# Attention to output projection without a fence, k tile 3 last, and the third head group's norm by columns inside attention's last units

## The chip, the cores and the metric

One core of a Trainium2 chip runs the whole program. The metric is the device time of one execution in microseconds; given is the median of three runs. PE is TensorE, DVE VectorE, ACT ScalarE, POOL GpSimd, SP the engine that issues the DMAs.

## The reference, cut to what matters

Two layers over 1024 tokens of width 1024. In each, three groups of attention heads write 1024 columns (A: 512, B: 256, C: 256), C's output is normalised per head, and one projection with w_out and the residual follow; then a gated MLP.

```python
def rmsnorm(x, g):
    xf = x.astype(jnp.float32)
    y = xf * lax.rsqrt(jnp.mean(xf * xf, axis=-1, keepdims=True) + EPS)
    return (y * g.astype(jnp.float32)).astype(x.dtype)
...
    o = from_blocks(lax.map(block, (to_blocks(q), pos.reshape(S // Q_BLOCK, Q_BLOCK))))
    o = rmsnorm(o, subln) * (1.0 - lam_init)
    return o.reshape(B, S, N_HEADS_C * -                meet(sp, l, 1)
...
+                sp.wait_ge(scores_done, (l + 1) * NS)
+                settle(sp)
                 for t in range(KT):
                     sp.dma_start(xT[:, t, :], x_d[t]).then_inc(x_back[t], 16)
+                sp.wait_ge(c_normed, l * 2 + 2)
                 load_down(0)
...
+                def sum_c():
+
+                    for c in range(2):
+                        pool.tensor_tensor(prob1a[:, c, :], xgh[:, 6 + c, :].bitcast(F32), xgl[:, 6 + c, :].bitcast(F32), ALU.add).then_inc(c_summed, 1)
+
                 def pool_unit(x, prev, nx, after):
+                    if x["k"] == NU - 2:
+                        sum_c()
...
+                        if x["k"] == NU - 1 and s < 2:
+                            act.wait_ge(c_summed, l * 2 + s + 1)
+                            act.activation(prob1b[:, s, :], prob1a[:, s, :], ACT.Square).then_inc(c_squared, 1)
+                        if x["k"] == NU - 1 and s == 5:
+                            act.wait_ge(c_stat, l * 2 + 2)
+                            act.activation(croot[:, :], ps[:, 2, 0:4 * TT], ACT.Sqrt, bias=eps, scale=1.0 / HD).then_inc(c_root, 1)
+                        if x["k"] == NU - 1 and s >= 6:
+                            c = s - 6
+                            act.wait_ge(c_inverted, l + 1)
+                            act.activation(crep[c].rearrange("p (m n) -> p m n", n=HD), cinv[:, 2 * TT * c:2 * TT * (c + 1)].unsqueeze(2).to_broadcast([P, 2 * TT, HD]),
+                                           ACT.Copy).then_inc(c_repeated, 1)
...
                 copy_part(last)
+                for c in range(2):
+                    act.wait_ge(c_normed, l * 2 + c + 1)
+                    act.activation(xgh[:, 6 + c, :], prob1b[:, c, :], ACT.Copy).then_inc(c_hi, 1)
                 hi_mix(last)
-                meet(act, l, 1)
...
+                        if x["k"] == NU - 1 and s == 5:
+                            dve.wait_ge(c_root, l + 1)
+                            dve.reciprocal(cinv[:, :], croot[:, :]).then_inc(c_inverted, 1)
...
+                    dve.scalar_tensor_tensor(two(prob1b[:, c, :]), two(prob1a[:, c, :]), small[:, 5:6], ps[:, 2 * c:2 * c + 2, :],
+                                             ALU.mult, ALU.mult).then_inc(c_normed, 1)
...
                 run_units(dve_unit, dve, step, after_first=mix_weight)
+                scale_c(0)
+                scale_c(1)
                 sum_output(unit(NU - 1))
-                meet(dve, l, 1)
...
+                lo_c(0)
+                lo_c(1)
...
+                def sum_squares_c(c):
+
+                    pe.wait_ge(c_squared, l * 2 + c + 1)
+                    for m in range(TT):
+                        o = 2 * (c * TT + m)
+                        ins = pe.matmul(ps[:, 2, o:o + 2], prob1b[:, c, m * P:(m + 1) * P], blk[:, 0:P:HD], start=True, stop=True)
+                    ins.then_inc(c_stat, 1)
+
+                def spread_c(c):
+
+                    pe.wait_ge(c_repeated, l * 2 + c + 1)
+                    for m in range(TT):
+                        ins = pe.transpose(ps[:, 2 * c + m // 4, m % 4 * P:(m % 4 + 1) * P], crep[c][:, m * P:(m + 1) * P], ident)
+                    ins.then_inc(c_spread, 1)
...
+                        if x["k"] == NU - 1 and s in (2, 3):
+                            sum_squares_c(s - 2)
...
                     value_product(unit(NU - 1), s)
-                meet(pe, l, 1)
...
+                    if s < 7:
+                        spread_c(s - 5)
+
+                def out_tile(t):
...
+                    pe.wait_ge(up_lo, l * (KT + FT) + t + 1)
+                    if t < 2:
+                        pe.wait_ge(c_normed, l * 2 + t + 1)
+                    else:
+                        pe.wait_ge(x_final, l * KT + KT + t - 1)
+                    for n, k in enumerate(OUT_ORDER):
+                        if t == 0 and n == 0:
+                            pe.wait_ge(mix_lo, l * NU + NU - 4 + MIX_CREDIT)
+                        if t == 0 and k >= 6:
+                            pe.wait_ge(c_lo, l * 2 + k - 5)
+                        if t == 0 and k == 3:
+                            pe.wait_ge(mix_lo, l * NU + NU + MIX_CREDIT)
                         ins = three(outs, wslot(w0h, t % 2)[:, k * P:(k + 1) * P], wslot(w0l, t % 2)[:, k * P:(k + 1) * P],
-                                    xgh[:, k, :], xgl[:, k, :], k == 0, k == KT - 1)
...
+                                    xgh[:, k, :], xgl[:, k, :], n == 0, n == KT - 1)
                     ins.then_inc(op_done, 1)
_V)
...
        x = x + jnp.concatenate([o_a, o_b, o_c], axis=-1) @ w_out[l]
        h = rmsnorm(x, norm_ffn[l])
        x = x + conv_gated_mlp(h, w_up[l], conv_w[l], conv_b[l], w_down[l])
```

## The kernel before, in words

Activations are kept transposed: 8 tiles of 128 channels by 1024 tokens. A product takes each operand as a high and a low part (`xgh`, `xgl` for activations, `w0h`, `w0l` for weights: ACT copies the high part, POOL or DVE subtracts it) and adds three matmuls, weights high on x high, low on high, high on low, for two halves of 512 tokens. A layer is a loop body written for each engine on its own; within an engine instructions go in order, and semaphores (`wait_ge`, `then_inc`) tie the engines. A few times per layer all five meet at a fence (`meet`, line 248): each drains, counts up `fence` and waits for the others.

Attention is 32 units, two halves of 512 queries for each of 16 heads, in the order B, C, A (`run_units`, line 387; unit 31 is the last, and heads 6 and 7 of A, units 28 to 31, fill the activation tile 3). A unit has eight steps s. In step s PE transposes four blocks of the probability map (line 1564), ACT copies them out (`pth`, line 920), DVE takes the low part (`ptl`, line 1255), and PE multiplies them with the values (lines 1545 and 1546), trailing by three steps (`LAG`). In step 6 PE transposes the reciprocal sums (line 1577), which ACT copies as `nrm` (line 894). The end of a unit for A heads is a tail over four engines: ACT copies one half of the sums (`osum`, line 903), DVE adds the other (line 1243), POOL scales by `nrm` (line 656), ACT writes the high part into `xgh` (line 908), POOL the low part into `xgl` (line 662). It runs one unit late, so the last unit's tail stands behind all units. C's heads write tiles 6 and 7, long before the A heads are through.

Then comes a fence, and behind it C's norm, over the tiles 6 and 7 as they are stored, channels by tokens: DVE adds high and low (line 1269), ACT squares (line 966), PE sums the squares over each head's 64 channels with a matrix of ones, which also repeats the sum over these channels (line 1606), ACT takes roots of all 128x1024 (line 969), DVE their reciprocals (line 1272) and the product with the gain (line 1273), ACT and DVE write the parts back (lines 972 and 1276). PE fills the time with the projection's first two output tiles, k tiles 0 to 5, with the sums between, and goes on with k tiles 6 and 7 once `c_lo` counts. Tiles 2 to 7 follow whole. Output tile t uses two PSUM banks, 2(t%2) and the next; ACT and POOL (lines 936 and 689) prepare its weights in slot t%2, after tile t-2 has released it; DVE adds the residual (line 1282) from `xT`, which SP loads back from DRAM behind the fence (line 592), followed by the first block of w_down (line 589) and the blocks of w_out (line 562).

## Time and profile before

| | us |
|---|---|
| median of three runs | 3072.34 |
| lowest and highest | 3071.37, 3073.06 |
| profiled execution, own time | 3072.32 |
| its span | 3070.5 |
| PE busy | 2919.4 |
| DVE busy | 2052.6 |
| ACT busy | 1325.1 |
| POOL busy | 475.8 |

The span runs from the first to the last instruction of the profiled execution; its own time has 1.8 us around it. Busy times overlap between engines. In the profile's rows the first figure is the start in us from the start of the span, the second the duration; in brackets stands how long the engine had been idle before and what released it.

### The profile page before, as it was taken

What the parts mean: (1) busy time and instruction counts of PE and PEld (TensorE: products, weight loads), DVE (VectorE), ACT (ScalarE), POOL (GpSimd) and SP (SyncE); (2) the same over time, 40 slices, a digit from 0 to 9 for tenths busy, and PEclk for the clock granted to TensorE, in tenths of its full rate; (3) what the DMA queues carried; (4) which work ended last, traced back from release to release, by engine and by line L of the source; (5) the groups of instructions that cost most, each with busy time, mean ns of one, the idle gap of its engine ahead of it and who ended that gap; (6) DMA issues with size and microseconds to landing.
All of it is one profiled execution on the core that took longest, in us unless ns stands there. A gap on an engine that the chain in (4) does not pass through costs nothing.

```text
span 3070.5 us, 39796 instructions
## 1 busy us (share of the span) xinstructions
PE 2919.4 (95%) x13464; PEld 2324.3 (76%) x13464; DVE 2052.6 (67%) x2321; ACT 1325.1 (43%) x1819; POOL 475.8 (15%) x243
## 2 busy tenths in 40 slices
PE   6999889998999999999999998899899999999997
PEld 5777656886778888888877785578677888888885
DVE  5877887993266556556668888879716565565556
ACT  3236787992331222222333387889623222222223
POOL 3121232222300000000131023312141000000002
PEclk8999999999999999999999999999999999999998
DMA  5354333323111211111135533334212111111112
GB/s 183 135 184 124 76 79 66 86 59 105 47 55 42 69 41 45 51 41 41 39 130 201 170 85 71 75 78 93 90 42 69 42 55 41 41 55 55 41 41 66
DMA packets 236927, 238.61 MB, mean 78 GB/s; under 512 B 59440, under 2 KB 199664, under 8 KB 236784
## 3 DMA queue, kind: packets, MB, share of 16 engines
q1 hardware_dynamic: 236784, 236.80, 27.1%
q8 instruction: 77, 1.26, 0.2%
q14 instruction: 66, 0.54, 0.1%
HBM read 185.91 MB, written 50.86 MB: 77 GB/s over the span
## 4 chain that ended last, share of the span: by engine, by line
PE 71%; issue 14%; DVE 9%; POOL 3%; ACT 2%; DMA 1%; ACTq 0%; SPq 0%; DVEq 0%; POOLq 0%
PE ps L1648 28%; PE ps L1663 15%; PE ps L1507 8%; PE ps L1564 6%; PE ps L1417 4%; PE ps L1545 3%; PE ps L1546 3%; PE ps L1541 2%; DVE ps L1153 2%; PE ps L1633 2%; POOL w0l L639 2%; DVE r L1138 1%; DVE prob L1222 1%; POOL rstd L628 1%; PE ps L1577 1%
## 5 line engine op out<-in xcount | busy, mean ns | idle before, releaser
L1507 PE MATMUL ps<-stack 128*128 128x512 f32 (+1 forms) x1152 | 354.2, 425 | 29.3 <-ACT prob L858 17.8
L1335 DVE TENSOR_TENSOR xT<-ps,xT 128x512 f32<-128x512 f32 x352 | 241.0, 690 | 204.0 <-PE ps L1663 203.7
L1564 PEld LDWEIGHTS ps<-cst,prob 128*128 128x128 f32 x2048 | 255.2, 142 | 116.3 <-issue 43.7
L1564 PE MATMUL ps<-cst,prob 128*128 128x128 f32 x2048 | 312.2, 275 | 31.2 <-DVE prob L1222 27.4
L639 POOL TENSOR_TENSOR w0l<-wraw,w0h 128x1024 fp32r<-128x1024 f32 x32 | 80.4, 2517 | 1601.5 <-ACT w0h L757 1601.5
L1507 PEld LDWEIGHTS ps<-stack 128*128 128x128 f32 (+1 forms) x1152 | 208.8, 191 | 137.7 <-ACT prob L858 53.2
L858 ACT ACTIVATE prob<-ps,nmx 128x1024 f32<-128x1024 f32 x256 | 284.4, 1111 | 21.3 <-PE ps L1564 11.3
L1300 DVE SCALAR_TENSOR_TENSOR cv<-u,vec,cv 128x1024 f32<-128x1024 f32 x176 | 225.8, 1283 | 90.8 <-ACT cv L993 80.4
L1255 DVE TENSOR_TENSOR ptl<-ps,pth 128x512 fp32r<-128x512 f32 x384 | 258.9, 684 | 40.5 <-ACT pth L920 37.1
L1005 ACT ACTIVATE ah<-cv 128x1024 fp32r<-128x1024 f32 x44 | 46.7, 1061 | 536.9 <-DVE cv L1313 536.9
L1648 PE MATMUL ps<-xgh,w0h 128*128 128x512 f32 x704 | 274.0, 389 | 2.6 <-ACT sq L985 2.6
L1156 DVE TENSOR_REDUCE nmx<-ps 128x1 f32<-128x1024 f32 x192 | 233.8, 1218 | 63.0 <-PE ps L1507 61.2
L1648 PE MATMUL ps<-xgl,w0h 128*128 128x512 f32 x704 | 273.9, 389 | 0.0
L1648 PE MATMUL ps<-xgh,w0l 128*128 128x512 f32 x704 | 273.9, 389 | 0.0
L1417 PE MATMUL ps<-xgh,w0h 128*128 128x512 f32 x736 | 241.1, 410 | 30.3 <-POOLq L251 11.3
L993 ACT ACTIVATE cv<-u,vec 128x1024 f32<-128x1024 f32 x88 | 109.7, 1246 | 352.3 <-DVE u L1294 351.8
L920 ACT ACTIVATE pth<-ps 128x512 fp32r<-128x512 f32 x384 | 228.5, 596 | 64.2 <-PE ps L1564 54.6
L1648 PE MATMUL ps<-xgh,w1h 128*128 128x512 f32 x640 | 250.4, 391 | 4.3 <-DVE u L1294 4.3
L1648 PE MATMUL ps<-xgl,w1h 128*128 128x512 f32 x640 | 250.4, 391 | 0.0
L1648 PE MATMUL ps<-xgh,w1l 128*128 128x512 f32 x640 | 250.1, 391 | 0.0
L1663 PE MATMUL ps<-ah,dnh 128*128 128x512 f32 x640 | 249.2, 389 | 0.0
L1663 PE MATMUL ps<-ah,dnl 128*128 128x512 f32 x640 | 249.0, 389 | 0.0
(210 smaller groups left out, 5707.0 us busy)
## 6 DMA issues: line engine op xcount, KB each, us to landing
wraw<-in_w_up SPq DMA_DIRECT2D x88, 512.0 KB, 4.7
draw<-in_w_down SPq DMA_DIRECT2D x22, 1024.0 KB, 4.9
wraw<-in_w_in SPq DMA_DIRECT2D x33, 512.0 KB, 3.9
stack<-ka_d SPq DMA_DIRECT2D x64, 256.0 KB, 5.7
vst<-v_d SPq DMA_DIRECT2D x48, 256.0 KB, 3.8
x_d<-xT SPq DMA_DIRECT2D x2, 4096.0 KB, 17.8
wraw<-in_w_out SPq DMA_DIRECT2D x16, 512.0 KB, 6.2
stack<-qc_d SPq DMA_DIRECT2D x64, 128.0 KB, 3.6
```

The costliest lines, as they stand in the source:

```text
L639: pool.tensor_tensor(wslot(w0l, it % 2), w, wslot(w0h, it % 2).bitcast(F32), ALU.subtract).then_inc(w_lo, 1)
L858: act.activation(two(dst), score_banks(i), ACT.Exp, bias=nmx[:, b, i:i + 1], scale=scale, accum_out=rsum[:, b, i:i + 1]).then_inc(exp_done, 1)
L920: act.activation((ptf if x["group"] == "C" else pth)[:, s % NPT, :], ps[:, 4 + s % 2, :], ACT.Copy).then_inc(pt_hi, 1)
L1156: dve.tensor_reduce(nmx[:, b, i:i + 1], src, AX.XY, ALU.max, negate=True).then_inc(max_done, 1)
L1255: dve.tensor_tensor(ptl[:, s % NPT, :], ps[:, 4 + s % 2, :], pth[:, s % NPT, :].bitcast(F32), ALU.subtract).then_inc(pt_lo, 1)
L1300: return dve.scalar_tensor_tensor(cv[:, c, :], u[:, c, k:k + T], vec[:, bass.ds(f + (V_CONV + 2 * k * FT + c * FT), 1)], cv[:, c, :], ALU. ...
L1335: ins = dve.tensor_tensor(xs, ps[:, 4 + j % 4, :], xs, ALU.add)
L1417: ins = pe.matmul(outs[b], a, x_[:, b * HALF:(b + 1) * HALF], start=start and n == 0, stop=stop and n == 2)
L1507: ins = pe.matmul(score_banks(i)[:, kh, :], st[q][0:rows, c0:c0 + P], st[k][0:rows, kh * HALF:(kh + 1) * HALF], start=n == 0, stop=n == le ...
L1564: ins = pe.transpose(ps[:, 4 + s % 2, m * P:(m + 1) * P], prob[:, b, m, s * P:(s + 1) * P], ident)
L1648: ins = pe.matmul(ps[:, base + 2 * c + b, :], a[:, o:o + P], x_[:, k, b * HALF:(b + 1) * HALF], start=k == 0 and n == 0, stop=k == KT - 1 ...
L1663: ins = pe.matmul(ps[:, 4 + j % 4, :], a[:, f, t * P:(t + 1) * P], x_[:, slot + f, b * HALF:(b + 1) * HALF], start=n == 0, stop=n == 5)
```

## The change

The fence between attention and the projection goes, on all five engines. C's norm moves ahead of attention's end and is done by columns:

- POOL adds high and low of the tiles 6 and 7 into `prob1a` at the start of its part of unit 30.
- ACT squares them into `prob1b` in steps 0 and 1 of unit 31.
- PE sums the squares in steps 2 and 3, now with a block of 128 tokens of the squares as weights and two columns of ones as the moving operand: the sums come out tokens by heads, 128x32 for both tiles.
- In step 5 ACT takes 128x32 roots, DVE their reciprocals. In steps 6 and 7 ACT repeats each 64 times into `ptf` (`crep`); PE transposes that back to channels by tokens into PSUM banks 0 to 3, behind the value products of steps 5 and 6.
- DVE multiplies from PSUM (`scale_c`), ACT copies the high parts, DVE subtracts (`lo_c`), now around the last unit's tail: on DVE the two multiplies stand ahead of its `osum`, on ACT the two copies ahead of the last head's `xgh`.
- The projection runs output tile by output tile, k tiles in the order 0 1 2 4 5 6 7 3. Tiles 0 and 1 wait for the norm's multiply, which reads their banks; k tiles 6 and 7 of tile 0 wait for `c_lo`, k tile 3 for the last unit's `mix_lo`.
- SP loads x back once all scores are done, and waits for the norm before the w_down block, since that lands where `prob1a` lay.

```diff
-                meet(sp, l, 1)
...
+                sp.wait_ge(scores_done, (l + 1) * NS)
+                settle(sp)
                 for t in range(KT):
                     sp.dma_start(xT[:, t, :], x_d[t]).then_inc(x_back[t], 16)
+                sp.wait_ge(c_normed, l * 2 + 2)
                 load_down(0)
...
+                def sum_c():
+
+                    for c in range(2):
+                        pool.tensor_tensor(prob1a[:, c, :], xgh[:, 6 + c, :].bitcast(F32), xgl[:, 6 + c, :].bitcast(F32), ALU.add).then_inc(c_summed, 1)
+
                 def pool_unit(x, prev, nx, after):
+                    if x["k"] == NU - 2:
+                        sum_c()
...
+                        if x["k"] == NU - 1 and s < 2:
+                            act.wait_ge(c_summed, l * 2 + s + 1)
+                            act.activation(prob1b[:, s, :], prob1a[:, s, :], ACT.Square).then_inc(c_squared, 1)
+                        if x["k"] == NU - 1 and s == 5:
+                            act.wait_ge(c_stat, l * 2 + 2)
+                            act.activation(croot[:, :], ps[:, 2, 0:4 * TT], ACT.Sqrt, bias=eps, scale=1.0 / HD).then_inc(c_root, 1)
+                        if x["k"] == NU - 1 and s >= 6:
+                            c = s - 6
+                            act.wait_ge(c_inverted, l + 1)
+                            act.activation(crep[c].rearrange("p (m n) -> p m n", n=HD), cinv[:, 2 * TT * c:2 * TT * (c + 1)].unsqueeze(2).to_broadcast([P, 2 * TT, HD]),
+                                           ACT.Copy).then_inc(c_repeated, 1)
...
                 copy_part(last)
+                for c in range(2):
+                    act.wait_ge(c_normed, l * 2 + c + 1)
+                    act.activation(xgh[:, 6 + c, :], prob1b[:, c, :], ACT.Copy).then_inc(c_hi, 1)
                 hi_mix(last)
-                meet(act, l, 1)
...
+                        if x["k"] == NU - 1 and s == 5:
+                            dve.wait_ge(c_root, l + 1)
+                            dve.reciprocal(cinv[:, :], croot[:, :]).then_inc(c_inverted, 1)
...
+                    dve.scalar_tensor_tensor(two(prob1b[:, c, :]), two(prob1a[:, c, :]), small[:, 5:6], ps[:, 2 * c:2 * c + 2, :],
+                                             ALU.mult, ALU.mult).then_inc(c_normed, 1)
...
                 run_units(dve_unit, dve, step, after_first=mix_weight)
+                scale_c(0)
+                scale_c(1)
                 sum_output(unit(NU - 1))
-                meet(dve, l, 1)
...
+                lo_c(0)
+                lo_c(1)
...
+                def sum_squares_c(c):
+
+                    pe.wait_ge(c_squared, l * 2 + c + 1)
+                    for m in range(TT):
+                        o = 2 * (c * TT + m)
+                        ins = pe.matmul(ps[:, 2, o:o + 2], prob1b[:, c, m * P:(m + 1) * P], blk[:, 0:P:HD], start=True, stop=True)
+                    ins.then_inc(c_stat, 1)
+
+                def spread_c(c):
+
+                    pe.wait_ge(c_repeated, l * 2 + c + 1)
+                    for m in range(TT):
+                        ins = pe.transpose(ps[:, 2 * c + m // 4, m % 4 * P:(m % 4 + 1) * P], crep[c][:, m * P:(m + 1) * P], ident)
+                    ins.then_inc(c_spread, 1)
...
+                        if x["k"] == NU - 1 and s in (2, 3):
+                            sum_squares_c(s - 2)
...
                     value_product(unit(NU - 1), s)
-                meet(pe, l, 1)
...
+                    if s < 7:
+                        spread_c(s - 5)
+
+                def out_tile(t):
...
+                    pe.wait_ge(up_lo, l * (KT + FT) + t + 1)
+                    if t < 2:
+                        pe.wait_ge(c_normed, l * 2 + t + 1)
+                    else:
+                        pe.wait_ge(x_final, l * KT + KT + t - 1)
+                    for n, k in enumerate(OUT_ORDER):
+                        if t == 0 and n == 0:
+                            pe.wait_ge(mix_lo, l * NU + NU - 4 + MIX_CREDIT)
+                        if t == 0 and k >= 6:
+                            pe.wait_ge(c_lo, l * 2 + k - 5)
+                        if t == 0 and k == 3:
+                            pe.wait_ge(mix_lo, l * NU + NU + MIX_CREDIT)
                         ins = three(outs, wslot(w0h, t % 2)[:, k * P:(k + 1) * P], wslot(w0l, t % 2)[:, k * P:(k + 1) * P],
-                                    xgh[:, k, :], xgl[:, k, :], k == 0, k == KT - 1)
...
+                                    xgh[:, k, :], xgl[:, k, :], n == 0, n == KT - 1)
                     ins.then_inc(op_done, 1)
```

On PE, the end of unit 31, before (L1545 and L1546 are the value products of steps 6 and 7, L1417 the projection's matmuls):

```order
L1544 REGISTER_ALU
L1545 MATMUL ps<-pth,vst 128x512
L1546 MATMUL ps<-ptl,vst 128x512
L1544 REGISTER_ALU
L1545 MATMUL ps<-pth,vst 128x512
L1546 MATMUL ps<-ptl,vst 128x512
L252 REGISTER_ALU
L1600 ISA
L1417 MATMUL ps<-xgh,w0h 128x512 x2
L1417 MATMUL ps<-xgh,w0l 128x512 x2
L1417 MATMUL ps<-xgl,w0h 128x512 x2
```

and with the change, from step 5's product on, where these lines are L1567, L1568 and L1439:

```order
L1568 MATMUL ps<-ptl,vst 128x512
L1582 MATMUL ps<-cst,ptf 128x128 x8
L1566 REGISTER_ALU
L1567 MATMUL ps<-pth,vst 128x512
L1568 MATMUL ps<-ptl,vst 128x512
L1582 MATMUL ps<-cst,ptf 128x128 x8
L1566 REGISTER_ALU
L1567 MATMUL ps<-pth,vst 128x512
L1568 MATMUL ps<-ptl,vst 128x512
L1632 ISA
L1639 REGISTER_ALU
L1439 MATMUL ps<-xgh,w0h 128x512 x2
```

Two groups of eight transposes (L1582) stand between the last three value products, the squares' sums (L1606) are no longer between the projection's matmuls, and the wait at the fence (L252) is gone.

On ACT, from step 5's copy of unit 31 (L920) on, before:

```order
L920 ACTIVATE pth<-ps 128x512
L918 REGISTER_ALU
L920 ACTIVATE pth<-ps 128x512
L893 REGISTER_ALU
L894 ACTIVATE nrm<-ps 128x512
L918 REGISTER_ALU
L920 ACTIVATE pth<-ps 128x512
L908 ACTIVATE xgh<-osum 64x512
L902 REGISTER_ALU
L903 ACTIVATE osum<-ps 64x512
L906 REGISTER_ALU
L908 ACTIVATE xgh<-osum 64x512
```

and with the change, where that copy is L932:

```order
L932 ACTIVATE pth<-ps 128x512
L946 ACT_TABLE_LOAD
L946 ACTIVATE croot<-ps,cst 128x32
L930 REGISTER_ALU
L932 ACTIVATE pth<-ps 128x512
L905 REGISTER_ALU
L906 ACTIVATE nrm<-ps 128x512
L950 ACTIVATE ptf<-cinv 128x1024
L930 REGISTER_ALU
L932 ACTIVATE pth<-ps 128x512
L920 ACTIVATE xgh<-osum 64x512
L950 ACTIVATE ptf<-cinv 128x1024
```

The load of the Sqrt table and the root, now of 128x32, stand between the copies of steps 5 and 6, the two repeats (L950) among the copies of steps 6 and 7; behind these rows come the last head's `osum` (L915), the two high parts of C (L968) and the last head's `xgh` (L920).

## Rows read from the trace of the kernel before

**Rows 1.** The page, busy us, share of the span, instructions of each engine.

```profile
PE 2919.4 (95%) x13464; PEld 2324.3 (76%) x13464; DVE 2052.6 (67%) x2321; ACT 1325.1 (43%) x1819; POOL 475.8 (15%) x243
```

**Rows 2.** Stretches: us, busy us (rows) by engine, PEclk, DMA share, GB/s.

```profile
698.40:704.00 5.60, 0.02 (x1) 0.03 (x1) 0.81 (x2) 1.22 (x2) 2.98 (x3) 0.84 0.00 0
704.00:710.60 6.60, 6.60 (x19) 5.23 (x20) 2.24 (x2) 3.40 (x3) 0.00 (x0) 0.62 0.85 312
...
730.50:739.70 9.20, 8.48 (x24) 6.39 (x24) 3.11 (x5) 2.74 (x3) 2.40 (x1) 0.68 0.00 0
```

**Rows 3.** Timeline, PE: start, us, line, out<-in, count, idle before and releaser.

```profile
372.55 1.11 PE L1564 MATMUL ps<-cst,prob 128*128 128x128 f32 x4 [3.08 <-DVE prob L1222]
...
392.55 0.65 PE L1564 MATMUL ps<-cst,prob 128*128 128x128 f32 x4 [1.36 <-DVE prob L1222]
...
703.98 1.21 PE L1417 MATMUL ps<-xgh,w0h 128*128 128x512 f32 x2 [5.67 <-POOLq L251]
...
710.57 3.59 PE L1606 MATMUL ps<-cv,cst 128*128 128x512 f32 x8
713.60 1.02 PE L1417 MATMUL ps<-xgh,w0h 128*128 128x512 f32 x2
...
730.47 1.22 PE L1417 MATMUL ps<-xgh,w0h 128*128 128x512 f32 x2 [4.03 <-DVE xgl L1276]
...
739.73 0.72 PE L1417 MATMUL ps<-xgh,w0h 128*128 128x512 f32 x2 [0.74 <-POOL w0l L689]
...
2202.37 1.22 PE L1417 MATMUL ps<-xgh,w0h 128*128 128x512 f32 x2 [5.67 <-POOLq L251]
```

**Rows 4.** Timeline, POOL's last row of attention, then DVE's in both layers.

```profile
702.42 1.26 POOL L662 TENSOR_TENSOR xgl<-osum,xgh 64x512 fp32r<-64x512 f32 x1 [0.80 <-ACT xgh L908]
...
721.42 6.55 DVE L1272 RECIPROCAL cv<-cv 128x1024 f32<-128x1024 f32 x1
...
729.20 2.43 DVE L1276 TENSOR_TENSOR xgl<-cv,xgh 128x1024 fp32r<-128x1024 f32 x2
...
2249.35 1.22 DVE L1282 TENSOR_TENSOR xT<-ps,xT 128x1024 f32<-128x1024 f32 x1 [10.69 <-PE ps L1417]
2260.23 1.22 DVE L1282 TENSOR_TENSOR xT<-ps,xT 128x1024 f32<-128x1024 f32 x1 [9.66 <-PE ps L1417]
```

**Rows 5.** Timeline, POOL, in unit 30 and in the projection.

```profile
683.56 1.28 POOL L656 TENSOR_TENSOR osum<-osum,nrm 64x512 f32<-64x512 f32 x1 [5.17 <-DVE osum L1243]
...
742.57 2.40 POOL L715 TENSOR_TENSOR rstd<-rstd,sq 128x1024 f32<-128x1024 f32 x1
```

**Rows 6.** Timeline, ACT, in unit 31 and behind the fence.

```profile
688.07 0.59 ACT L920 ACTIVATE pth<-ps 128x512 fp32r<-128x512 f32 x1
...
705.19 2.13 ACT L966 ACTIVATE cv<-u 128x1024 f32<-128x1024 f32 x2 [2.91 <-DVE u L1269]
```

**Rows 7.** Stretches at the end (the narrow ones PE alone), then its weight loads.

```profile
3044.70:3048.40 3.70, 3.58 (x16) 3.49 (x16) 0.00 (x0) 1.32 (x2) 0.00 (x0) 0.50 0.00 0
...
3053.00:3054.00 1.00, 1.00 (x6) 0.50 0.00 1
3054.00:3055.00 1.00, 0.84 (x8) 0.99 0.91 282
...
3054.77 0.86 PEld L1695 LDWEIGHTS ps<-cst,z 128*128 128x128 f32 x8 [0.37 <-ACT z L1037]
```

**Rows 8.** Timeline, ACT, a table load and the operation behind it.

```profile
225.74 1.28 ACT L877 ACT_TABLE_LOAD   x1
227.04 0.20 ACT L877 ACTIVATE small<-small 128x2 f32<-128x2 f32 x1
```

**Rows 9.** DVE's line 1395, count, min/median/max ns, first and last start.

```profile
L1395 DVE TENSOR_TENSOR e<-ps,r x4: 1223/1224/1226, 3051.8 to 3058.4; 128x1024 f32<-128x1024 f32 x4
```

**Rows 10.** DMA issues of 703 to 740: count, KB each, median us to landing.

```profile
xT<-x_d SPq DMA_DIRECT2D x8, 512.0 KB, 6.7
wraw<-in_w_out SPq DMA_DIRECT2D x3, 512.0 KB, 13.8
```

More of the change, by code:

```diff
@@ L381, in own_items @@
             return y["items"] - ahead(y) if y else 0
+        crep = [ptf[:, 2 * c:2 * c + 2, :].rearrange("p m n -> p (m n)") for c in range(2)]
         def second_map(q):
@@ L1263, in _ @@
                 run_units(dve_unit, dve, step, after_first=mix_weight)
+                scale_c(0)
+                scale_c(1)
                 sum_output(unit(NU - 1))
-                meet(dve, l, 1)
-                for c in range(2):
-                    dve.tensor_tensor(u[:, c, 0:T], xgh[:, 6 + c, :].bitcast(F32), xgl[:, 6 + c, :].bitcast(F32), ALU.add).then_inc(c_summed, 1)
-                for c in range(2):
-                    dve.wait_ge(c_root, l * 2 + c + 1)
-                    step(dve.reciprocal(cv[:, c, :], cv[:, c, :]))
-                    dve.scalar_tensor_tensor(cv[:, c, :], u[:, c, 0:T], small[:, 5:6], cv[:, c, :], ALU.mult, ALU.mult).then_inc(c_normed, 1)
-                for c in range(2):
-                    dve.wait_ge(c_hi, l * 2 + c + 1)
-                    dve.tensor_tensor(xgl[:, 6 + c, :], cv[:, c, :], xgh[:, 6 + c, :].bitcast(F32), ALU.subtract).then_inc(c_lo, 1)
+                lo_c(0)
+                lo_c(1)
                 step(dve.memset(u[:, :, 0:1], 0.0))
@@ L1614, in _ @@
                     ins.then_inc(op_done, 1)
-                for t in range(2, KT):
-                    pe.wait_ge(up_lo, l * (KT + FT) + t + 1)
-                    pe.wait_ge(x_final, l * KT + KT + t - 1)
-                    out_terms(t, 0, KT).then_inc(op_done, 1)
+                for t in range(KT):
+                    out_tile(t)
                 def up(f, par):
@@ L1684, in _ @@
                 pe.drain().then_inc(fence, 1)
[L1685 removed]
+            pe.wait_ge(fence, L * 5 + 5)
             for m in range(TT):
```

54 lines of the change are left out of this document (16 added, 38 removed).

## The prediction

> **What bounds the kernel now.** Start with the page's busy shares: TensorE (PE) is busy 95% of the span [rows 1], so only a stretch where PE stands still, runs at the lower clock or does avoidable work can pay. The granted clock by stretch finds such a place behind attention in the first layer [rows 2]: PE is idle (0.02 us busy of 5.60), restarts at a mean of 0.62, and restarts again at 0.68 after 730.5. Next, PE's own rows [rows 3]: the projection's first matmul starts at 703.98 after 5.67 us idle; the squares' sums, 8 rows, run from 710.57 to 713.60; then 4.03 us idle until DVE's xgl; and tile 2 (the third of eight) starts at 739.73, 0.74 us late, held by the split of its weights. The second layer shows the same 5.67 at 2202.37.
>
> What PE waits for in those gaps stands in the other engines' rows [rows 4]: until 703.68 (702.42 + 1.26) the tail of the last A head, which ends with POOL's xgl; then the C norm, with two reciprocals of 6.55 us in a row on DVE, the second only at 721.42.
>
> A tile is 24 pairs of matmuls. Two neighbouring tiles' adds on DVE start at 2249.35 and 2260.23 [rows 4], so at the full clock (2.4 GHz) a tile takes 10.88 and a k tile 1.36. The 35.75 us from 703.98 to 739.73 thus hold 2 x 10.88 = 21.76 of tile work, 3.03 of squares' sums, 4.03 + 0.74 = 4.77 of idle time, and 6.19 that remains: the price of two restarts at the lower clock.
>
> **The change, part by part.** I follow the first layer; times are on its trace's axis.
>
> *POOL's sums.* Two adds of 128x1024, at 2.40 each (a row of the same shape) 4.80 us, go ahead of POOL's scaling for unit 29, which starts at 683.56 after 5.17 us without work [rows 5]. They fit with 0.4 to spare; if they took twice as long, ACT's copy of that head would come some 2 us late. Cost: nothing.
>
> *ACT's squares.* The copy of step 0 runs from 688.07 for 0.59; behind it comes a square of 1.06 (two took 2.13) [rows 6], and after step 1's copy another, so the copy of step 2 starts at 691.15.
>
> *PE's sums by columns.* 8 matmuls with two moving columns for each tile, in steps 2 and 3. The trace has the like at its end: 8 matmuls with one column are 16 rows, 3.49 us of weight loads at a granted clock of 0.50 [rows 7]. At the full clock I take half, 1.75 a group; 16 rows at the pace of the closing transposes (eight in 0.86) would be 1.72. Bounds: 3.49, and 0.86 should a matmul be one row. Group one 690.4 to 692.15, step 3 to 693.05, group two to 694.8, then steps 4 and 5 back to back; step 6 waits for its ptl until 696.9; the product of step 5 (value products trail by three) ends at 699.6.
>
> *Root and reciprocal.* ACT copies step 5 at 696.4, loads the Sqrt table from 697.0 to 698.3 (1.28), takes the root of 128x32 in 0.3 (a 128x2 took 0.20) [rows 8], and DVE the reciprocal in 0.35 (in proportion to 6.55 for 1024, with 0.15 on top). ScalarE's next operation starts 0.02 after a table load: 225.74 + 1.28, then 227.04 [rows 8]. The Trainium skill (ScalarE: Activation LUTs, What ACT_TABLE_LOAD costs) adds a flush and puts a switch at 2.66 us; by that the time would be 2 x 1.38 = 2.8 us above mine; these rows disagree.
>
> *Repeat and spread.* ACT: step 6's copy, nrm, the first repeat 699.5 to 700.6, step 7's copy, a head's copy, the second repeat 701.6 to 702.65, at 1.06 each like a square. No row shows ACT reading one element 64 times. A gain isn't to be had, since as many elements are written; above I allow twice, 2.1. I take 1.06, since DVE's 128x1024 with a repeated operand takes 1.224 [rows 9] and one without 1.22 [rows 4]. PE: 8 transposes in 0.86 [rows 7], 700.6 to 701.5; step 6's product; 8 more 702.65 to 703.5; the last product to 704.1. So **tile 0 starts at 704.1**, where it started at 703.98: the fence's 5.67 us are paid out again inside a longer last unit.
>
> *What no longer stands in the tiles.* DVE's first norm multiply (about 1.3) ends near 703.1, so tile 0's wait for it is over. The k tiles 0, 1, 2, 4, 5 cover 6.8 us, to 710.9. Behind the second multiply (704.9) come DVE's osum (705.7) and the two xgl subtractions of 1.22 [rows 4]: c_lo at about 707.1 and 708.3, needed at 710.9 and 712.3. k tile 3 is needed at 713.6; POOL's osum (1.26), ACT's copy (0.6) and POOL's xgl (1.26) [rows 4, 6] end at 709: 4.6 us to spare. In its old place, fourth, k tile 3 would be needed at 708.2 and wait 1 us. Tile 1's wait, for the second multiply, is long past. Squares' sums, 4.03 idle, two reciprocals: gone. Tile 2's weights: tile 0 ends at 715, hi (1.06) and lo (2.40) at 718.5; tile 1 runs to 725.9. So 0.74 goes too.
>
> *SP.* The eight x loads behind the fence now go out once the scores are done, about 684.6; landing takes 6.7 each (median) [rows 10]; the first add comes at 715, so they are back. SP then waits for the C norm (704.9), and behind that wait stand the w_down block and the w_out blocks, which used to queue behind the x loads. Even at 13.8 us to landing, their median there [rows 10], the third w_out block is in at 719.5 and split by 723, before 725.9.
>
> **Sum.** Tile 2 starts at 704.1 + 21.76 = 725.9 against 739.73: 13.9 us a layer. From there on PE works through tiles and MLP in the order of before, so the gain carries to the end, twice: 27.7. The profiled execution took 3072.32 (span 3070.5), 0.02 below the median of the runs: 3072.3 - 27.7 = **3044.6**. Under 0.2% (6 us) a measurement of this kernel can't tell from no change.
>
> **Bounds of this case.** If a column sum is one row, tile 0 starts up to 1.8 sooner: 3041. If the repeats take 2.1, two more us a layer: 3048.8. Column sums of 3.49 come with the low clock, next. Own range 3041 to 3048.8.
>
> **Rivals.**
>
> *The clock falls* (0.17). PE gets thinner in the last unit: two groups whose matmuls move two columns, then waits of about 1.0 and 0.7 us between transposes. If the clock falls for that, tile 0 restarts at 1.2 GHz, as now: the nine pairs from 703.98 to 710.57 took 6.59 instead of 9 x 0.453 = 4.08, 2.5 a layer, 5 in all: 3049.6. For: the one-column matmuls ran 3.58 us at 0.50 throughout [rows 7]. Against: after a gap of 1.36 us four transposes took 0.65, only after 3.08 did they take 1.11 [rows 3]; the longest thin piece here is 1.75, with products between. The Trainium skill (TensorE: Matmul & The Clock Gate, Part 4: PE-mode transpose) says that transposes don't count as busy for the clock; by it the spread would bring this rival about, at this same 3049.6. The trace speaks against that: in the closing transposes the granted clock went from 0.50 to 0.99 within 3053 to 3055 [rows 7].
>
> *The table switch is dearer inside the unit* (0.04): 1.38 a layer by the rule above, 3047.4.
>
> *More is saved* (0.10). The unit's steps wait on each other, and my serial placing may count time twice; if the last unit grows by 2.5 us less than I have it, 3039.6.
>
> *Slower* (0.02). The thin stretch drops the clock at the first column sums and it stays at 1.2 GHz through the unit and all of tile 0. PE's work from 690.4 on, 11.7 us (3.5 sums, 1.7 spread, 6.5 transposes and products), and tile 0's 10.9 then double: 22.6 lost against 13.9 won, 3072.3 + 2 x 8.7 = 3089.7. It decides from 13.9 us of PE work at the low clock a layer. Against: the matmuls that started at 703.98 ran at a mean of 0.62 up to 710.6 [rows 2], so the low clock had ended within those 6.6 us.
>
> *It does not do what it says* (0.02): tile 0's new wait for the C norm, or c_lo at the sixth k tile, holds PE as long as the fence and the 4.03 did. c_lo has 3.8 us to spare, but both hang on ACT's queue, where one late copy delays all behind it. With 14 us more of wait: 3072.
>
> **Numbers.** My forecast has 0.65, so 3044.6. The range of 3040 to 3052 leaves out the two last rivals and the ends of the others. Faster by over 0.2%: 0.65 + 0.17 + 0.04 + 0.10 = 0.96; same 0.02; slower 0.02.
>
> **What would show it.** Right: no idle PE over 1.5 us from the last unit to the third tile; the first projection matmul within a us of 704; column sums near 1.75 a group; pairs of projection matmuls every 0.45 from the start; granted clock 1.00 throughout; tile 2 near 726. Wrong: pairs every 0.85 at the start of tile 0 (the clock), a PE wait on xgl or prob1b (the norm is late), repeats over 2 us, a gap of over 1 us behind the table load, or POOL's scaling for unit 29 after 685.

## The result, and the profile after

| | before | after |
|---|---|---|
| median (lowest to highest), us | 3071.93 (3071.37 to 3073.06) | 3043.57 (3042.47 to 3045.04) |
| profiled execution, its span | 3072.32, 3070.5 | 3045.04, 3043.2 |

Four runs each, on one chip; the ratio is 0.9911, with a 95% interval of 0.9896 to 0.9926. The change is faster by 28 us; 3044.6 had been forecast, with a range of 3040 to 3052.

PE does about the same work in a shorter span, as the page says (before in [rows 1]):

```profile
PE 2910.2 (96%) x13544; PEld 2325.3 (76%) x13544; DVE 2025.0 (67%) x2315; ACT 1324.0 (44%) x1821; POOL 488.1 (16%) x247
```

The place of the change, in the timeline of PE, first layer and then the second. The first landing of x came later in this execution (15.9 us of wait at the start against 15.0), which is most of the 1.13 us by which its axis lies behind that of before: unit 30's transposes of the reciprocal sums (`dinv`) start at 686.41, and before at 685.28. I measure from that row to the start of tile 2.

```profile
686.41 0.60 PE L1614 MATMUL ps<-cst,dinv 128*128 128x128 f32 x4
...
691.53 1.84 PE L1575 MATMUL ps<-cst,prob1b 128*128 128x2 f32 x16
...
694.16 1.84 PE L1575 MATMUL ps<-cst,prob1b 128*128 128x2 f32 x16
695.86 0.70 PE L1601 MATMUL ps<-cst,prob 128*128 128x128 f32 x4
...
697.22 1.06 PE L1601 MATMUL ps<-cst,prob 128*128 128x128 f32 x4
...
702.51 1.09 PE L1582 MATMUL ps<-cst,ptf 128*128 128x128 f32 x8 [0.35 <-ACT ptf L950]
...
704.74 1.09 PE L1582 MATMUL ps<-cst,ptf 128*128 128x128 f32 x8 [0.66 <-ACT ptf L950]
...
706.13 0.62 PE L1439 MATMUL ps<-xgh,w0h 128*128 128x512 f32 x2
706.59 0.63 PE L1439 MATMUL ps<-xgh,w0l 128*128 128x512 f32 x2
...
727.91 0.62 PE L1439 MATMUL ps<-xgh,w0h 128*128 128x512 f32 x2
...
2170.83 0.60 PE L1614 MATMUL ps<-cst,dinv 128*128 128x128 f32 x4
...
2186.04 1.09 PE L1582 MATMUL ps<-cst,ptf 128*128 128x128 f32 x8 [0.77 <-ACT ptf L950]
...
2189.65 0.62 PE L1439 MATMUL ps<-xgh,w0h 128*128 128x512 f32 x2
...
2211.43 0.62 PE L1439 MATMUL ps<-xgh,w0h 128*128 128x512 f32 x2
```

The same rows of before, as far as [rows 3] does not have them:

```profile
685.28 0.60 PE L1577 MATMUL ps<-cst,dinv 128*128 128x128 f32 x4
...
2183.66 0.60 PE L1577 MATMUL ps<-cst,dinv 128*128 128x128 f32 x4
...
2238.13 0.72 PE L1417 MATMUL ps<-xgh,w0h 128*128 128x512 f32 x2 [0.72 <-POOL w0l L689]
```

Where before had 5.67 us of wait and pairs at half speed [rows 3], tile 0 follows the last value product without a gap, at a pair every 0.453 us, and two tiles take 21.78 us (727.91 - 706.13) where they took 35.75. From unit 30's row to tile 2 it is 41.50 us in the first layer (before 739.73 - 685.28 = 54.45) and 40.60 in the second (before 54.47): 12.95 and 13.87 us saved. With 1.13 us lost at the start and 1.01 and 0.60 won in the two long stretches behind tile 2, that is the 27.3 us between the two spans.

The first layer has a flaw that the second has not. The granted clock by stretch (the columns are those of [rows 2]; the last row is the second layer's unit 31):

```profile
690.00:696.00 6.00, 6.00 (x50) 5.54 (x49) 3.35 (x6) 3.83 (x6) 0.73 (x1) 1.00 1.02 411
696.00:698.00 2.00, 2.00 (x12) 1.70 (x10) 0.69 (x1) 0.60 (x1) 1.28 (x1) 0.58 0.41 164
698.00:700.00 2.00, 2.00 (x10) 1.66 (x9) 0.69 (x1) 1.67 (x2) 0.00 (x0) 0.57 0.01 4
700.00:706.00 6.00, 4.99 (x34) 3.91 (x33) 3.12 (x5) 4.62 (x8) 1.27 (x1) 1.00 0.00 0
...
2176.00:2190.00 14.00, 12.52 (x91) 10.64 (x90) 7.41 (x11) 9.27 (x15) 2.54 (x2) 1.00 0.38 153
```

Right behind the second group of column sums the clock falls to its lower level (1.2 GHz), and four transposes take 1.06 instead of 0.60. It is back at 1.00 before the spread. That costs the 0.90 us by which the first layer's stretch is longer than the second's: unit 31's row like the one of unit 30 comes 13.80 us behind it instead of 12.48, and 0.42 of that is won back, since the first wait for `ptf` is then 0.35 instead of 0.77.

ACT's and DVE's timelines show the norm itself, and POOL's the tail of the last head:

```profile
691.10 1.06 ACT L943 ACTIVATE prob1b<-prob1a 128x1024 f32<-128x1024 f32 x1
...
698.92 1.28 ACT L946 ACT_TABLE_LOAD   x1
700.22 0.29 ACT L946 ACTIVATE croot<-ps,cst 128x32 f32<-128x32 f32 x1
...
701.41 1.05 ACT L950 ACTIVATE ptf<-cinv 128x1024 f32<-128x1024 f32 x1
```

```profile
700.54 0.35 DVE L1278 RECIPROCAL cinv<-croot 128x32 f32<-128x32 f32 x1 [0.91 <-ACT croot L946]
...
705.87 1.28 DVE L1283 SCALAR_TENSOR_TENSOR prob1b<-prob1a,small,ps 128x1024 f32<-128x1024 f32 x1 [0.94 <-PE ps L1582]
...
707.90 3.45 DVE L1289 TENSOR_TENSOR xgl<-prob1b,xgh 128x1024 fp32r<-128x1024 f32 x2
```

```profile
679.60 4.76 POOL L684 TENSOR_TENSOR prob1a<-xgh,xgl 128x1024 f32<-128x1024 f32 x2
684.68 1.28 POOL L662 TENSOR_TENSOR osum<-osum,nrm 64x512 f32<-64x512 f32 x1 [0.32 <-DVE osum L1259]
...
707.94 2.33 POOL L662 TENSOR_TENSOR osum<-osum,nrm 64x512 f32<-64x512 f32 x1 [2.93 <-DVE osum L1259]
711.08 1.42 POOL L668 TENSOR_TENSOR xgl<-osum,xgh 64x512 fp32r<-64x512 f32 x1 [0.81 <-ACT xgh L920]
```

### The profile page after: what moved, and what is told of

It is laid out like the page before. It is cut to its first block, busy times and chain, and to the rows that moved or that the text cites. A ratio compares the mean times of both kernels' runs of the same rounds, so it can differ in the third digit from the quotient of the medians.

```text
span 3043.2 us, 39932 instructions
## 1 busy us (share of the span) xinstructions
PE 2910.2 (96%) x13544; PEld 2325.3 (76%) x13544; DVE 2025.0 (67%) x2315; ACT 1324.0 (44%) x1821; POOL 488.1 (16%) x247
## 3 DMA queue, kind: packets, MB, share of 16 engines
q8 instruction: 77, 1.26, 0.2%
## 4 chain that ended last, share of the span: by engine, by line
PE 73%; issue 12%; DVE 9%; POOL 2%; ACT 2%; DMA 1%; SPq 0%; ACTq 0%; DVEq 0%; POOLq 0%
PE ps L1679 29%; PE ps L1694 15%; PE ps L1529 8%; PE ps L1601 6%; PE ps L1439 6%; PE ps L1567 3%; PE ps L1568 3%; PE ps L1563 2%; DVE ps L1169 2%; POOL w0l L645 2%; PE ps L1664 2%; DVE r L1154 1%; DVE prob L1238 1%; POOL rstd L634 1%; PE ps L1614 1%
## 5 line engine op out<-in xcount | busy, mean ns | idle before, releaser
L1679 PE MATMUL ps<-xgh,w0h 128*128 128x512 f32 x704 | 274.0, 389 | 2.6 <-ACT sq L1001 2.6
L932 ACT ACTIVATE pth<-ps 128x512 fp32r<-128x512 f32 x384 | 228.7, 596 | 65.8 <-PE ps L1601 56.3
L1694 PE MATMUL ps<-al,dnh 128*128 128x512 f32 x640 | 249.0, 389 | 0.0
```

The costliest lines, as they stand in the source:

```text
L932: act.activation((ptf if x["group"] == "C" else pth)[:, s % NPT, :], ps[:, 4 + s % 2, :], ACT.Copy).then_inc(pt_hi, 1)
L1679: ins = pe.matmul(ps[:, base + 2 * c + b, :], a[:, o:o + P], x_[:, k, b * HALF:(b + 1) * HALF], start=k == 0 and n == 0, stop=k == KT - 1 ...
L1694: ins = pe.matmul(ps[:, 4 + j % 4, :], a[:, f, t * P:(t + 1) * P], x_[:, slot + f, b * HALF:(b + 1) * HALF], start=n == 0, stop=n == 5)
```

## Experiments

"Stretch" is unit 30's row to tile 2, in the two layers of the one execution of each kernel that was profiled; "before" in the last column is the median of the kernel before on the same chip. Rows with the same figure there share a chip, as do the first two rows.

| kernel | stretch, layer 1 | layer 2 | median, us | before |
|---|---|---|---|---|
| before | 54.45 | 54.47 | 3071.93 | |
| the change | 41.50 | 40.60 | 3043.57 | 3071.93 |
| e1, fence put back | 50.06 | 49.37 | 3057.21 | 3070.44 |
| e2, k tiles 0 to 7 | 46.20 | 47.27 | 3050.81 | 3070.44 |
| e5, one group of sums | 39.12 | 39.12 | 3037.41 | 3070.44 |
| e7, fence alone taken out | 49.29 | 49.07 | 3056.62 | 3070.44 |
| a0, the change again | 41.52 | 43.14 | 3044.16 | 3070.04 |
| e3, 32 columns in the sums | 40.60 | 40.60 | 3043.52 | 3070.04 |
| e4, table early | 43.16 | 43.12 | 3044.80 | 3070.04 |
| e6, table early, copies late | 40.72 | 39.52 | 3040.50 | 3070.04 |
| e8, e6 with 32 columns | 39.51 | 39.50 | 3041.17 | 3071.77 |
| e9, sums spread | 39.80 | 39.80 | 3040.93 | 3071.77 |
| e10, e9 with e6 | 39.04 | 39.02 | 3036.20 | 3070.52 |

The rest of the program is the same in all of them and still varies: tile 2 of the first layer to unit 30 of the second takes 1439.43 (e2) to 1443.93 us (before). One cause can be seen. PE waits for DVE ahead of the up projection in every kernel, for 2.61 or 2.89 us, and behind that wait the clock falls in some layers and not in others. In the first layer of before it does (rows of 1.05 us follow):

```profile
807.90 1.11 PE L1633 MATMUL ps<-xgh,w1h 128*128 128x512 f32 x2 [2.61 <-DVE xgl L1052]
```

In the changed kernel it does not in the first layer, and does in the second behind the same wait:

```profile
796.24 0.73 PE L1664 MATMUL ps<-xgh,w1h 128*128 128x512 f32 x2 [2.89 <-DVE xgl L1068]
...
2279.77 0.98 PE L1664 MATMUL ps<-xgh,w1h 128*128 128x512 f32 x2 [2.89 <-DVE xgl L1068]
2280.54 1.05 PE L1664 MATMUL ps<-xgh,w1l 128*128 128x512 f32 x2
```

So a few us of a median are chance, and small effects are read from the stretch.

**e1_fence: the fence alone put back.**

```diff
 # SP (the other four engines likewise, at the end of their attention)
-                sp.wait_ge(scores_done, (l + 1) * NS)
-                settle(sp)
+                meet(sp, l, 1)
```

> The changed kernel with the fence between attention and projection put back on all five engines; the norm by columns and the order of the k tiles stay. My theory: tile 0 cannot start before the slowest engine has ended its attention work, and in the profile of the change that is POOL's last xgl, which ends near 712.5 us, where tile 0 started at 706.13. So tile 0 starts some 6 us later in each layer behind an idle stretch of 5 to 6 us on PE, and runs its first rows at the lower clock as behind the same wait before (8 rows of 1.16 where a row at the full clock is 0.62, so some 2 us more). Together about 8 us a layer and a time near 3059.5 us. Rival 1, the wait only moves time that the tiles would lose anyway: 3043.6 us, and tile 2 where the change has it. Rival 2, the fence carries nearly all of the change's gain and the norm little: 3065 us or more.

Measured 3057.21 us, 0.9961 of before (0.9947 to 0.9975). PE's timeline:

```profile
701.84 1.09 PE L1584 MATMUL ps<-cst,ptf 128*128 128x128 f32 x8 [0.66 <-ACT ptf L950]
...
708.86 1.22 PE L1441 MATMUL ps<-xgh,w0h 128*128 128x512 f32 x2 [5.46 <-POOLq L253]
709.87 1.06 PE L1441 MATMUL ps<-xgh,w0l 128*128 128x512 f32 x2
```

The stretch grows by 8.56 and 8.77 us: in the first layer 5.46 of wait and 2.92 for a restart at the lower clock (two tiles take 24.70 instead of 21.78), together 8.38 of the 8.56. That is the theory's price of 8 us. Rival 1 falls; rival 2's 3065 does too.

**e7_fence_only: before without its fence, the norm as it was.**

```diff
-                meet(pe, l, 1)
+                pe.wait_ge(mix_lo, l * NU + NU - 4 + MIX_CREDIT)
...
+                    if t == 0:
+                        pe.wait_ge(mix_lo, l * NU + NU + MIX_CREDIT)
                     out_terms(t, 3, 6)
```

The other engines lose the fence likewise, and SP waits for the scores instead.

> The kernel before with the fence alone taken out and the last mixed low half waited for ahead of k tile 3; the norm of C in the old way, with its row sums and two long reciprocals on DVE, and the old order of the k tiles. My theory: tile 0 can start at the end of the last unit's VP, near 704 us less the 5.7 us of the fence's wait, so near 698.4, but the waits for the norm stay (4.03 us near 730 and about 0.7 near 739 in the trace of before lie between the tiles); these waits move forward with PE, so they get longer by as much as PE came earlier. Only what the fence cost beyond that comes back: 0 to 4 us a layer, a time of 3064 to 3072 us, 3068 the likeliest. Rival, fence and norm are two separate costs that add: 5.7 us of wait and 2 us of slow rows a layer, 3056 us. Rival 2, the fence carries the whole gain: 3043.6 us.

Measured 3056.62 us (0.9954; 0.9938 to 0.9971): my theory was wrong, and by the median the first rival is right in size. By the stretches, which are 5.16 and 5.40 us shorter than before's, neither is: the theory had 0 to 4 us a layer, that rival 7.7. DVE's timeline, of before and of e7, whose unit 30 starts 1.07 us sooner (684.21):

```profile
703.88 2.36 DVE L1269 TENSOR_TENSOR u<-xgh,xgl 128x1024 f32<-128x1024 f32 x2 [3.59 <-POOLq L251]
713.63 6.55 DVE L1272 RECIPROCAL cv<-cv 128x1024 f32<-128x1024 f32 x1 [7.39 <-ACT cv L969]
```

```profile
699.27 3.45 DVE L1267 TENSOR_TENSOR u<-xgh,xgl 128x1024 f32<-128x1024 f32 x2
707.75 6.55 DVE L1270 RECIPROCAL cv<-cv 128x1024 f32<-128x1024 f32 x1 [5.04 <-ACT cv L968]
```

The norm's chain stood behind the same fence: without it DVE starts 3.5 us and takes its first reciprocal 4.8 us sooner, measured from unit 30's row. So the waits in the tiles did not grow by what PE had won. They stay, as PE's timeline of e7 shows:

```profile
703.43 5.40 PE L1604 MATMUL ps<-cv,cst 128*128 128x512 f32 x8 [2.08 <-ACT cv L965]
...
724.60 1.22 PE L1415 MATMUL ps<-xgh,w0h 128*128 128x512 f32 x2 [3.49 <-DVE xgl L1274]
```

Taking the fence away is worth 5.16 and 5.40 us of stretch with the old norm, and 8.56 and 8.77 with the new one. By the same rows the new norm (with its order of k tiles) is worth 4.39 and 5.10 us with the fence, and 7.79 and 8.47 without. Each wait covered part of the other.

**e2_order: k tiles from 0 to 7.**

```diff
-OUT_ORDER = (0, 1, 2, 4, 5, 6, 7, 3)
+OUT_ORDER = (0, 1, 2, 3, 4, 5, 6, 7)
```

> The changed kernel with the k tiles of the projection in the order 0 to 7, everything else as it is. My theory: k tile 3, which needs the last mixed low half, is then asked for as the fourth of a tile: four steps of about 1.02 us behind tile 0's start at 706.13, so near 710.2 us in layer 0, and the low half comes from POOL near 712.5. PE waits 2 to 2.5 us in each layer (the prediction said 1 us), one wait of that length can also let the clock fall for a stretch of some 2 us: 3048 us, between 3045.5 and 3051. Rival, the order is worth nothing, since the low half is in time in either place: 3043.6 us and no wait in tile 0.

Measured 3050.81 us (0.9937; 0.9921 to 0.9954), the upper end of the range given. PE's timeline and POOL's last row of the first layer:

```profile
710.86 0.89 PE L1439 MATMUL ps<-xgh,w0h 128*128 128x512 f32 x2 [2.14 <-POOL xgl L668]
711.54 1.05 PE L1439 MATMUL ps<-xgh,w0l 128*128 128x512 f32 x2
```

```profile
709.40 1.41 POOL L668 TENSOR_TENSOR xgl<-osum,xgh 64x512 fp32r<-64x512 f32 x1 [0.80 <-ACT xgh L920]
```

A wait of 2.14, and behind it the clock falls in both layers, so that two tiles take 26.30 and 25.92 us instead of 21.78. The order is worth 4.1 to 4.5 us a layer.

**e5_one_sum: the second group of sums left out.**

```diff
-                        if x["k"] == NU - 1 and s in (2, 3):
+                        if x["k"] == NU - 1 and s == 2:
```

The root reads the first group's sums for both tiles, so the heads of tile 7 are normed with the sums of tile 6 (a group is a tile's heads over all tokens, not half of the tokens, as the expectation has it); this kernel leaves out a part of the computation.

> The changed kernel without the second group of 16 two-column matmuls of the column sums: the second half of the tokens is normed with the first half's sums (so this part of the computation is left out). The square root then needs the first group only. My theory: in the last two units PE is the engine that sets the pace, so each of its instructions there is paid in full: 16 x 0.106 us = 1.70 us a layer less, 3.4 us in all, a time near 3040.2 us; 1 to 2 us more would go in layer 0 if the fall of the granted clock to 0.50 behind these matmuls goes with them. Rival, ACT's chain (squares, table, root, the eight spread rows) sets the end of the last unit: then PE only waits for ptf longer, and the time stays at 3043.6 us within 0.5.

Measured 3037.41 us (0.9890; 0.9873 to 0.9906). The stretch is 39.12 us in both layers, 1.48 below the changed kernel's layer without a fall, of the 1.70 that a group takes. So for these rows the last unit is bound by PE, but for about 0.2 us. The clock stayed at 1.00 in both layers.

**a0_control: the change again**, no edit.

> The changed kernel once more, as a control on the chip of the next three kernels and for a second look at the granted clock. In its first profile the clock fell to 0.50 behind the 32 two-column matmuls in layer 0 (1.7 us of full clock lost) and not in layer 1, and the profile with the fence put back shows the same. Theory, these matmuls bring a fall by chance: in some profiles one layer, in others the other, both or none; 3042 to 3045 us. Rival, layer 0 alone has something that starts it: a fall in layer 0 again and none in layer 1.

Measured 3044.16 us (0.9916; 0.9903 to 0.9930). The clock fell in both layers of the profiled execution, and in the second layer that cost more: 43.14 against 40.60, 2.54 us. The rival falls.

**e3_wide_sums: the same sums with 32 moving columns.**

```diff
-                        o = 2 * (c * TT + m)
-                        ins = pe.matmul(ps[:, 2, o:o + 2], prob1b[:, c, m * P:(m + 1) * P], blk[:, 0:P:HD], start=True, stop=True)
+                        o = 32 * (c * TT + m)
+                        ins = pe.matmul(ps[:, 2, o:o + 32], prob1b[:, c, m * P:(m + 1) * P], blk[:, 0:P:4], start=True, stop=True)
```

The root reads every 16th of these columns.

> The changed kernel with the column sums taken with 32 moving columns instead of 2 (the same stationary squares, 16 times the output columns, of which every 16th is read). Theory: the fall of the granted clock in the last unit comes from these 32 matmuls being thin. With 32 columns each still costs about what the weights' load costs, 0.106 us, and the clock stays at 1.00 in both layers: 0 to 1 us a layer less, 3041.5 to 3043.5 us. Rival 1, the 0.44 us waits for ptl in the same stretch start the fall and the width does nothing: same clock rows, 3043.6 us. Rival 2, the columns are paid: 16 x 32 columns take 0.2 us or more each, 3 us a layer more, 3050 us.

Measured 3043.52 us (0.9912; 0.9897 to 0.9927). The columns cost nearly nothing (1.87 and 1.88 for 1.84), and the clock did not fall in either layer, with the same wait of 0.44 ahead of the sums. The stretches were 40.60 twice. PE's timeline:

```profile
692.99 1.88 PE L1575 MATMUL ps<-cst,prob1b 128*128 128x32 f32 x16
...
700.44 1.09 PE L1582 MATMUL ps<-cst,ptf 128*128 128x128 f32 x8 [0.78 <-ACT ptf L950]
```

By the stretches that is 3.46 us less than the control's 41.52 and 43.14; the median is only 0.64 lower, because the rest of the program took 2960.9 us in the profiled execution against 2957.8 in the control's (the span less the two stretches).

**e4_table and e6_table_head: the table loaded early; then the copies moved as well.**

```diff
+                        if x["k"] == NU - 1 and s == 3:
+                            act.activation(small[:, 8:9], eps, ACT.Sqrt)
 # e6 in addition
-                        if s == 7 and prev:
+                        if s == 7 and prev and x["k"] < NU - 1:
                             hi_mix(prev)
...
                                            ACT.Copy).then_inc(c_repeated, 1)
+                        if x["k"] == NU - 1 and s == 7:
+                            hi_mix(prev)
```

> The changed kernel with one small Sqrt more on ACT early in the last unit, so that the 1.28 us load of the square root's table falls into a gap of ACT and not between the second group of sums and the root. Theory: PE waits 0.35 to 0.77 us for the first spread group and 0.66 for the second, and ACT's chain to the first is then 1.28 us shorter: the first wait goes, the second stays, 0.3 to 0.8 us a layer less, 3042 to 3043 us. Rival, the table load was the limit and all of it comes back: 2.6 us less, 3041 us. Rival 2, the early load pushes the pth evictions behind it and PE waits there: no change or up to 2 us more.

> The kernel before this one, with the mixing copies of the unit ahead (two of 0.6 us on ACT) put behind the second spread group's input in the last unit as well. Theory: ACT's two ptf rows then follow each other without the copy between, PE's second wait of 0.66 us goes too: together with the early table 0.9 to 1.4 us a layer less than the changed kernel, 3041 to 3042 us. Rival, the copies that come later make the projection's first k tiles late: tile 0 waits up to 1.2 us for xgh and nothing is gained, 3043 to 3045 us.

e4 measured 3044.80 us (0.9919; 0.9905 to 0.9932): no gain. Its clock fell in both layers, and 43.16 and 43.12 hide what the table is worth; by this run alone that stays open. e6 measured 3040.50 us (0.9908; 0.9893 to 0.9923). Its second layer, without a fall, took 39.52 us, 1.08 below the 40.60 of the changed kernel; its first, with one, 40.72. The second wait of 0.66 is gone there, and tile 0 does not wait.

**e8_wide_head: e6 with the 32 columns of e3.**

> The early table, the later mixing copies and the column sums of 32 columns together. Theory: the wide sums keep the clock at 1.00 in the last unit of both layers, as in the run with them alone (40.60 us from the unit's first row to tile 2 in both layers), and the two moves on ACT bring the 39.52 us that the second layer of the kernel with them alone took without a fall: 39.5 us in both layers, against 41.5 and 43.1 in the control. So 4 to 5 us below the control, 3038.5 to 3040 us. Rival, the falls are chance: one layer in two falls again and takes 41 to 42.5 us, 3040.5 to 3042 us.

Measured 3041.17 us (3039.34 to 3042.74; ratio 0.9905, 0.9888 to 0.9921). The stretches came as expected, 39.51 and 39.50; the median lies above the 3040 that they had promised. PE's timeline:

```profile
699.65 1.09 PE L1586 MATMUL ps<-cst,ptf 128*128 128x128 f32 x8 [0.35 <-ACT ptf L952]
...
701.08 1.09 PE L1586 MATMUL ps<-cst,ptf 128*128 128x128 f32 x8
```

Against e3, neither with a fall, the first wait went from 0.78 to 0.35 and the second from 0.66 to none: 1.09 us a layer. The copies stand behind the first repeat in both kernels, so the first wait's 0.43 is the table's; that settles what e4 left open.

**e9_spread_sums and e10_spread_head: two-column sums, eight rows behind each of four steps; then with e6's moves on ACT.**

`sum_squares_c` takes half of a group's blocks and counts `c_stat` behind the second half.

```diff
-                        if x["k"] == NU - 1 and s in (2, 3):
-                            sum_squares_c(s - 2)
+                        if x["k"] == NU - 1 and 1 < s < 6:
+                            sum_squares_c((s - 2) // 2, s % 2)
```

> The changed kernel with the two-column matmuls as they are, but 8 behind each of four steps of the last unit where it has 16 behind each of two. Theory: what lets the clock fall is many thin matmuls close together, as one group of 16 alone brought no fall in either layer: with 8 at a time between steps of wide products the clock stays at 1.00 in most layers; against that, the root waits for sums that end one step later (0.5 us or so a layer): 3041 to 3044 us, no fall. Rival, the number of thin matmuls in the unit decides, or any stretch with them: a fall in at least one layer of 1.7 to 3.4 us of clock, 3044 to 3046 us.

> The spread two-column sums together with the two moves on ACT (early table, later mixing copies). Theory: the spread sums alone took 39.80 us from the last unit's first row to tile 2 in both layers, with waits of 0.35 and 0.66 us ahead of the two spread groups; the moves on ACT took the second wait away in the run with wide sums, so 39.1 us in both layers and no fall of the clock: 1.3 us below the spread sums alone, 3039.5 us. Rival, the early table or the moved copies bring another wait in their place, as tile 0's first xgh or a late pth: 39.8 us or more, 3041 us.

e9 measured 3040.93 us (0.9902; 0.9886 to 0.9919) and e10 3036.20 us (3035.80 to 3038.21; 0.9891, 0.9874 to 0.9907), the fastest here that computes everything, 8 us below the control, which ran on another chip (0.9891 of before against 0.9916). No fall in any of the four layers. e10 lies 3 us below the 3039.5 expected with the stretches that were expected; the rest of the program took 2956.3 us in it and 2958.4 in e9, so most of these 3 us are not its merit. By the stretches, both layers together, it is 1.5 us shorter than e9 and 3.1 shorter than the changed kernel would be without a fall. The granted clock of e10 in both last units:

```profile
688.00:702.00 14.00, 13.65 (x101) 11.96 (x101) 8.26 (x13) 11.25 (x18) 3.00 (x3) 1.00 0.51 206
2170.00:2184.00 14.00, 13.65 (x99) 12.05 (x98) 8.41 (x11) 10.61 (x17) 2.54 (x2) 1.00 0.43 173
```

e9's stretch is 0.80 shorter than the changed kernel's without a fall, where I had expected half a us more; unit 30's row to unit 31's like row is 12.10 instead of 12.48 (eight rows take 0.81 and sixteen 1.70, and step 6 no longer waits for its `ptl`), and the first wait for `ptf` is 0.35 instead of 0.77.

## Why the prediction was right

Step by step, with the terms as the prediction put them.

- **Tile 0 starts at 704.1.** That is 18.82 us behind unit 30's row. The second layer, without a fall, has 2189.65 - 2170.83 = 18.82; the first 19.72. The parts agree: column sums 1.70 a group (taken: 1.75), table 1.28, root 0.29 (0.3), reciprocal 0.35, repeats 1.05 (1.06), the first wait 0.77 without a fall (about 1.0), the second 0.66 (about 0.7).
- **No flush at the table.** The root starts at 700.22, 0.02 behind the table load's end, as [rows 8] had it. The Trainium skill's switch of 2.66 us (ScalarE: Activation LUTs, What ACT_TABLE_LOAD costs) doesn't agree with these rows. PE pays 0.43 us of the 1.28 (e3 to e8).
- **Tile 2 at 725.9, 13.9 us a layer.** Without a fall 13.87, with one 12.95. The fall is the error of the sum here: the two stretches save 26.8 us, not 27.7. That the median came 1 us below the forecast all the same is not the sum's doing: the rest of the program varies by more than that, and no trace shows which layers fell in the executions that were not profiled.
- **POOL's sums cost nothing.** 4.76 us, and the scaling behind them waits another 0.32 for DVE, so POOL was not late.
- **The waits in the tiles go.** Between tile 0 and tile 2 PE has no idle time: reciprocals, c_lo, the last low half and the weights are all in time.
- **k tile 3: 4.6 us to spare, and 1 us of wait in its old place.** This term was mis-sized. POOL's osum took 2.33 instead of 1.26, and its xgl ended at 712.50, when k tile 3 came at 706.13 + 7 x 1.36 = 715.65: 3.1 us to spare. In the old place the wait was 2.14, with a slow restart behind it that the prediction had not counted (e2: 4.1 to 4.5 us a layer instead of 1).
- **The rival "the clock falls".** It did, at another place and price. The prediction had it at tile 0 for 2.5 us; the spread and its waits of 0.35 to 0.78 left the clock at 1.00 everywhere. It fell earlier, behind the column sums, for 0.90 to 2.54 us, so the sign "granted clock 1.00 throughout" failed. The rival "slower" had the place, the thin column sums, but let the low clock last through tile 0; in the first layer it lasted some 3.4 us (an estimate from the 0.58 and 0.57 above).
- **What the fall hangs on.** It did not come always: in 9 of the 12 layers profiled with 16 rows of two columns behind each of two steps (the change, e1, e2, a0, e4, e6), and in none of the 10 with 32 columns, with one such group, or with eight rows at a time (e3, e5, e8, e9, e10). On the two chips where both kinds are on record it is 8 of 10 layers (e1, e2; a0, e4, e6) against 0 of 4 (e5; e3); if the kind made no difference, four layers picked from these 14 would all be without a fall 15 times in 1001. That these sums bring it about is borne out by that, and most directly by e3, where only their columns and the root's way of reading them differ. e8, e9 and e10 ran on chips on which no kernel with a fall is on record, so for them alone the chip remains a rival. Which of the 12 layers escapes, no run told.
- **Which half of the change pays.** The prediction booked the whole as one sum, and rightly so: alone, fence and norm gain 14 us (e7) and 13 (e1) by the medians, but 10.6 and 9.5 of the 26.8 us by the stretches. The medians seem to add up; the rows, which leave out the varying rest, show that each half alone gets less, since the other's wait remains. The rest of the program, the span less the two stretches, took 2961.6 us in before and 2961.1 in the changed kernel, but 2954.7 in e1, 2954.2 in e2 and 2955.8 in e7. The granted clock goes with it: PE's busy time x (1 - PEclk), added up over windows of 2 us outside the two stretches, makes 31.6 and 29.9 us in the first two and 25.5, 24.4 and 26.5 in the others. The edits need not be the reason: a0, the changed kernel once more on another chip, has 2957.8 and 27.1. Why the clock falls less in one execution than in another stays open.

## What to carry to other kernels

When a fence and a long chain behind it both hold the bounding engine, ask which engines' work the fence also delays: removing one wait moves the other chain too (e7), and the gain is read from the stretch between two fixed rows, not from the wait's length. A wait of some 2 us on PE can be paid twice, once as idle time and once at the lower clock (e2), so an order that puts the late operand last can be worth more than its wait. Matmuls that use PE for a weight load and hardly any columns can be made wider at hardly any cost (e3: 1.87 us for 1.84), or set apart between wide ones; both kept the clock up here.

## What the hardware showed that was not expected

DVE and POOL held each other up. DVE's two subtractions of line 1289 took 1.22 and 2.31 us, as its row by line has it (count, shortest, median, longest in ns):

```profile
L1289 DVE TENSOR_TENSOR xgl<-prob1b,xgh x4: 1224/1766/2309, 707.9 to 2192.6; 128x1024 fp32r<-128x1024 f32 x4
```

The first of them, at 707.90, took the 1.22. POOL's osum, started 0.04 us behind it, took 2.33 where the same operation alone takes 1.28, and DVE's second subtraction, started while that ran, took the 2.31. The excess is 1.05 on POOL and 1.09 on DVE, each about what was left of the other engine's instruction: they went one after the other, not both more slowly. e1 shows it from the other side. There DVE meets the fence before it subtracts, POOL has ended by then, and neither is held up in either layer:

```profile
L1290 DVE TENSOR_TENSOR xgl<-prob1b,xgh x4: 1218/1221/1226, 708.6 to 2200.0; 128x1024 fp32r<-128x1024 f32 x4
```

```profile
705.04 1.26 POOL L661 TENSOR_TENSOR osum<-osum,nrm 64x512 f32<-64x512 f32 x1 [2.92 <-DVE osum L1260]
```

e7, without the fence, has it again with other instructions: DVE's two adds of line 1267 took 3.45 us, and 2.36 in before, behind the fence. The Trainium skill (SBUF — State Buffer, SBUF: two separate sides) says that the two engines share a pair of ports which one instruction holds to its end, while the other waits; the durations agree. In the changed kernel it is free, since k tile 3 comes last; in e2, whose POOL osum took 2.33 as well, PE pays for it.
